# Gate's gelu in the mixer tile, a fifth FFN weight slot, other homes for early up slabs, first norms' roots on ScalarE

**Profiler page.** How to read it: one execution, slowest core, us unless ns; L and a number is a source line. 1 busy time by engine, 2 the same in 40 slices (tenths; PEclk the granted TensorE clock), 3 DMA queues, 4 the chain that set the end, 5 groups by cost and what they waited for, 6 DMA issues and landing times.

```text
span 1788.6 us, 35205 instructions; the slowest of 8 cores (1778.7 to 1788.6 us)
## 1 busy us (share of the span) xinstructions
PE 1682.6 (94%) x11456; PEld 849.3 (47%) x11456; DVE 1196.1 (67%) x2030; ACT 1012.2 (57%) x1363; POOL 414.9 (23%) x678
## 2 busy tenths in 40 slices
PE   4967999799999999999999999999999999999997
PEld 2434454355544555544444445445554555544443
DVE  2488975469573696837975497837967278775944
ACT  3676671167743588625763478435884477932601
POOL 4243522113220141202411051102411013111500
PEclk8978999999999999999999999999999999999999
DMA  9997779947873545537645545536445354444644
GB/s 196 244 230 178 152 167 198 230 144 151 238 212 130 180 142 200 166 130 233 216 158 195 177 166 211 176 133 199 164 168 200 119 181 143 175 156 150 230 147 141
DMA packets 110338, 318.69 MB, mean 178 GB/s; under 512 B 9680, under 2 KB 40656, under 8 KB 110160
## 3 DMA queue, kind: packets, MB, share of 16 engines
q1 hardware_dynamic: 75888, 275.43, 45.5%
q0 software_dynamic: 34272, 41.03, 14.6%
HBM read 288.11 MB, written 59.77 MB: 194 GB/s over the span
## 4 chain that ended last, share of the span: by engine, by line
PE 74%; DMA 11%; issue 5%; DVE 4%; ACT 3%; POOL 2%; DVEq 0%; ACTq 0%; POOLq 0%; SPq 0%
PE pb L842 38%; PE pb L860 24%; PE pb L1084 6%; PE pb L1042 4%; DMA ringF<-wslab 3%; DMA ringF<-w_up 2%; DMA ringA<-wslab 2%; DMA Va<-w_down 2%; PE pb L815 1%; DMA Va<-w_in 1%; DVE aT L949 1%; ACT raw L932 1%; ACT PT L1071 1%; DVE facc L949 1%; ACT aT L1195 1%
## 5 line engine op out<-in xcount | busy, mean ns | idle before, releaser
L842 PE MATMUL pb<-hT,ringF 128*128 128x512 bf16 x2880 | 666.9, 380 | 14.9 <-DMA ringF<-wslab 7.3
L842 PEld LDWEIGHTS pb<-hT,ringF 128*128 128x128 bf16 x2880 | 269.3, 98 | 326.4 <-issue 29.6
L1071 ACT ACTIVATE PT<-pb,prm 128x1024 bf16<-128x1024 f32 (+1 forms) x288 | 295.3, 1062 | 90.1 <-DVE pb L1064 35.9
L860 PE MATMUL pb<-ringF,aT 128*128 128x512 bf16 x1440 | 330.0, 379 | 7.9 <-DMA ringF<-w_down 3.8
L828 POOL TENSOR_TENSOR sm<-sm 128x1 f32<-128x1 f32 (+1 forms) x128 | 100.4, 787 | 682.2 <-DVE sm L825 657.7
L860 PEld LDWEIGHTS pb<-ringF,aT 128*128 128x128 bf16 x1440 | 137.0, 98 | 169.1 <-issue 14.8
L1219 DVE TENSOR_TENSOR xf<-pb,xf 128x512 f32<-128x512 f32 x192 | 131.8, 688 | 126.9 <-PE pb L860 124.4
L842 PE MATMUL pb<-hT,ringA 128*128 128x512 bf16 x832 | 199.4, 384 | 3.9 <-DMA ringA<-wslab 1.9
L1204 DVE TENSOR_TENSOR aT<-pb,aT 128x512 bf16<-128x512 f32 x192 | 131.1, 685 | 86.3 <-PE pb L842 82.0
L1084 PE MATMUL pb<-Va,PT 128*128 128x129 bf16 x2176 | 175.2, 221 | 6.0 <-DVE acp L877 2.4
L1084 PEld LDWEIGHTS pb<-Va,PT 128*128 128x128 bf16 x2176 | 145.2, 98 | 74.1 <-issue 23.5
(11 more groups left out here) (134 smaller groups left out, 1915.3 us busy)
## 6 DMA issues: line engine op xcount, KB each, us to landing
ringF<-wslab SPq DMA_DIRECT2D x242, 512.0 KB, 4.6
ringA<-wslab SPq DMA_DIRECT2D x88, 512.0 KB, 5.1
xr<-x SPq DMA_DIRECT2D x48, 512.0 KB, 6.6
x<-xr SPq DMA_DIRECT2D x32, 512.0 KB, 3.7
xf<-x SPq DMA_DIRECT2D x32, 512.0 KB, 9.9
out<-xf SPq DMA_DIRECT2D x32, 512.0 KB, 3.1
ringF<-w_up POOLq DMA_DIRECT2D x22, 512.0 KB, 9.9
wslab<-ringF SPq DMA_DIRECT2D x22, 512.0 KB, 7.4
```

The costliest lines, as they stand in the source:

```text
L842: last = e.matmul(bank(p), lhsT=w[:, kk, cc * 128:(cc + 1) * 128], rhs=src[:, hf * 4 + kk, :], start=(hf == 0 and kk == 0), stop=(hf == 1 ...
L860: last = e.matmul(bank(p), lhsT=src[:, k0 + hf * 4 + kk, t * 128:(t + 1) * 128], rhs=w[:, kk, :], start=(hf == 0 and kk == 0), stop=(hf == ...
L1071: last_exp = op("act", act_us(2 * wid, ptr=1), lambda e, s=s, pt=pt, wid=wid, h=h: e.activation(out=PT[:, pt.s, :, 0:wid], in_=psum[:, s.s ...
```

**Old kernel.**

| | us |
|---|---|
| median of 3 runs | 1798.54 |
| lowest and highest | 1798.39, 1802.28 |
| profiled execution, its own time | 1791.09 |
| span of its slowest core (core 2) | 1788.6 |
| spans of the eight cores | 1778.7 to 1788.6 |
| TensorE busy | 1682.6 (94%) |
| VectorE busy | 1196.1 (67%) |
| ScalarE busy | 1012.2 (57%) |
| Pool busy | 414.9 (23%) |
| mean granted TensorE clock, core 2 | 0.983 |

**Reference program.**

```python
def rms_norm(x, g, eps=EPS):
    x32 = x.astype(jnp.float32)
    y = x32 * lax.rsqrt(jnp.mean(x32 * x32, axis=-1, keepdims=True) + eps)
    return (y * g.astype(jnp.float32)).astype(x.dtype)

# reference(), x: (16, 2048, 1024) float32, one layer
h = rms_norm(x, norm1_g[l])
proj = h @ w_in[l]                                   # (1024, 2560)
lru_x, lru_gate, q, k, v = jnp.split(proj, ...)      # 512 columns each
lru_x = causal_dwconv(lru_x, lru_conv_w[l], lru_conv_b[l])      # width 4
lru_h = rg_lru(lru_x, ...)       # a = exp(-8 r softplus(-lam)); h_t = a h_{t-1} + u_t
out_a = jax.nn.gelu(lru_gate, approximate=True) * lru_h
# 4 heads, 2 softmax maps each, block-causal mask, relative bias
out_b = diff_attention(q, k, v, rel_bias, lam, diff_subln_g[l], lambda_init)
mixed = jnp.concatenate([out_a, out_b], axis=-1)
x = x + mixed @ w_out[l]                             # (1024, 1024)
h = rms_norm(x, norm2_g[l])
gate, val = jnp.split(h @ ffn_w_up[l], 2, axis=-1)   # (1024, 6144)
gate = causal_dwconv(gate, ffn_conv_w[l], ffn_conv_b[l])        # width 3
x = x + (jax.nn.gelu(gate, approximate=True) * val) @ ffn_w_down[l]   # (3072, 1024)
return rms_norm(x, final_norm_g)
```

**Patch.**

- The gelu of the gate projection is written to the first four of the mixer tile's eight parts (`mixTs[:, gi % 2, 0:4, :]`), and the recurrent branch multiplies it there in place. The tile `gg` (4 KB per partition) goes.
- `ringF` has five slots in place of four.
- In the first use, `up` slabs 0 and 1 (four half slabs) had fixed homes in `aT` and now go into ring slots. Half slabs (2, 0), (2, 1) and (3, 0) get fixed homes in `aT[:, 16:20]`, `aT[:, 12:16]` and `aT[:, 20:24]`.
- The roots of the first norms of groups 0 and 1 are computed as exp(-0.5 ln(mean + eps)) on ScalarE, in place of an addition on VectorE and a power on Pool. A one element exp at the start loads the table.
- The order of the input projections' slabs is V, K, Q, G, L (it was V, Q, G, K, L), the order of the first transfers is another, the first x tile goes by SyncE, and the priorities of the first groups are set anew.
- The scheduler's model holds a transfer on the Pool queue back until the eighth transfer before it has landed.

```diff
--- before.py
+++ after.py
@@ -180,6 +180,7 @@
         avail = {e: [] for e in engs}
         line = {"sp": 2.0, "pool": 0.0}
         line_t = 0.0
+        gone8 = []
         clock = {"w": 0, "warm": False, "busy": {}}
         cur_tab = None
         left = {}
@@ -228,6 +229,8 @@
                     t = n.ready + slack.get(e, 0.0)
                     if t < fe:
                         t = fe
+                    if n.dma and e == "pool" and len(gone8) >= 8 and gone8[-8] > t:
+                        t = gone8[-8]
                     if cb is not None and t > cb[0][0] + 1e-9 and n.pri >= cb[0][1]:
                         continue
                     sl = []
@@ -283,6 +286,8 @@
                         gone -= step
                 line[e] += n.dma / (262e3 if n.tag == "ldw" else RATE.get(n.tag, 370e3))
                 n.fin = max(t, line_t) + 2.2 + min(line[e] / PART[e], line[e] + line[other])
+                if e == "pool":
+                    gone8.append(n.fin)
                 free[e] = t + ((0.8 if n.tag == "ldw" else 0.5) if e == "pool" else 0.7 if n.tag == "ldw" else 0.45)
             elif e == "pe":
                 w = int(t / WIN)
@@ -527,7 +532,7 @@
     x1_d = nc.dram_tensor("x1", [ntok, D], F32).ap()
     wsl_d = nc.dram_tensor("wslab", [NSLAB, 128, 2048], BF16).ap()
 
-    NRA, NRF, NPT, NXR = 4, 4, 3, 5
+    NRA, NRF, NPT, NXR = 4, 5, 3, 5
     NSW = 2
 
     with ExitStack() as st:
@@ -546,10 +551,9 @@
         qTs = T("qT", [128, 2, 4, G], BF16)
         mixTs = T("mixT", [128, 2, 8, G], BF16)
         aT = T("aT", [128, 24, G], BF16)
-        gg = T("gg", [128, 4, G], BF16)
         bdw = T("bdw", [128, 2, 4, 128], BF16)
         ident = T("ident", [128, 128], BF16)
-        sm = T("sm", [128, 260], F32)
+        sm = T("sm", [128, 264], F32)
         xc = T("xc", [128, 2, G], F32)
         xcb = T("xcb", [128, G], BF16)
         thr = T("thr", [128, G], F32)
@@ -595,7 +599,7 @@
         def smalloc(name, n):
             SM[name] = (smn[0], n)
             smn[0] += n
-            assert smn[0] <= 260
+            assert smn[0] <= 264
             b_sm[name] = Buf(name)
 
         def smv(name, a=0, b=None):
@@ -604,7 +608,7 @@
 
         for name, n in [("lam", 1), ("neglam", 1), ("e1", 1), ("e2", 1), ("s1", 1), ("s2", 1), ("cneg", 4), ("nba", 4),
                         ("nbx", 4), ("c2neg", 4), ("subg2", 1), ("mhalf", 1), ("rs", 8), ("rs2n", 4), ("sso", 4),
-                        ("rstdo", 4), ("tmp4", 4), ("lq", 128), ("gate", 1)]:
+                        ("rstdo", 4), ("tmp4", 4), ("lq", 128), ("gate", 1), ("epsn", 1), ("warm", 1)]:
             smalloc(name, n)
         for kind in ("n1", "n2", "nf"):
             for par in range(2):
@@ -653,16 +657,15 @@
 
         def load_x(src_d, gi, t, tile, pool_, reads=(), **kw):
             v = VT(pool_)
-            v.ld = node({"pool": 1.0} if src_d is x_d and gi < 2 else {"sp": 0.1}, lambda e: e.dma_start(out=tile[:, v.s, :], in_=src_d[x_rows(gi, t), :]), reads=list(reads),
+            v.ld = node({"pool": 1.0} if src_d is x_d and gi < 2 and (gi, t) != (0, 0) else {"sp": 0.1}, lambda e: e.dma_start(out=tile[:, v.s, :], in_=src_d[x_rows(gi, t), :]), reads=list(reads),
                      writes=[v], dma=524288, tag="ldx", **kw)
             return v
 
         node({"sp": 0.1}, lambda e: e.dma_start(out=prm[:, 0:nsmall], in_=par_d[:, 0:nsmall]), writes=[b_prm],
              dma=nsmall * 512, tag="prm", pri=-9)
-        FIRST = ["x00", "s00", "x01", "s01", "x02", "x03", "s10", "s11", "x10", "x11", "x12", "x13", "s20", "s21", "stg",
-                 "s30", "s31", "prm", "s40", "s41"]
+        FIRST = ["x00", "s00", "x01", "s01", "x02", "x03", "s10", "s11", "s20", "s21", "prm", "x10", "x11", "x12", "x13", "s30", "s31", "stg", "s40", "s41"]
         QP = {k: -20 + 0.1 * i for i, k in enumerate(FIRST)}
-        x0 = [load_x(x_d, 0, t, xr, P_xr, pri=QP["x0%d" % t]) for t in range(NT)]
+        x0 = [load_x(x_d, 0, t, xr, P_xr, pri=QP["x0%d" % t] if t else -30) for t in range(NT)]
         stg_v = lambda: xf[:, stg_vt.s:stg_vt.s + 2, :].rearrange("p a b -> p (a b)")
         idn = Buf()
         node({"sp": 0.1}, lambda e: e.dma_start(out=stg_v()[:, 0:128], in_=stg_d[:, 0:128]), writes=[stg_vt, idn],
@@ -672,7 +675,10 @@
         ngfb = npar - D
         node({"pool": 1.0}, lambda e: e.dma_start(out=prm[:, nsmall:ngfb], in_=par_d[:, nsmall:ngfb]), writes=[b_prmb],
              dma=(ngfb - nsmall) * 512, tag="prm", pri=QP["prm"])
-        op("pool", 0.6, lambda e: e.memset(smv("mhalf"), -0.5), writes=[b_sm["mhalf"]], pri=-19.95)
+        op("pool", 0.6, lambda e: e.memset(smv("mhalf"), -0.5), writes=[b_sm["mhalf"]], pri=-40)
+        op("dve", 0.1, lambda e: e.memset(smv("epsn"), EPS), writes=[b_sm["epsn"]], pri=-40)
+        op("act", 0.2, lambda e: e.activation(out=smv("warm"), in_=smv("epsn"), func=AF.Exp), reads=[b_sm["epsn"]],
+           writes=[b_sm["warm"]], tab="E", pri=-40)
         op("pool", 0.6, lambda e: e.memset(Va[:, 0:8, :, 128:130], 1.0), writes=b_V[0:8])
 
         op("dve", 0.2, lambda e: e.tensor_copy(out=ident[:], in_=sv("ident")), reads=[idn, stg_vt], writes=[b_ident])
@@ -719,8 +725,8 @@
 
         hT_of = lambda gi: KT[:, 2:4, :, :].rearrange("p a b c -> p (a b) c") if gi == 1 else hT[:, :, :]
         b_hT_of = lambda gi: b_hT1 if gi == 1 else b_hT
-        gg_of = lambda gi: aT[:, 20:24, :] if gi == 1 else gg[:, :, :]
-        b_gg_of = lambda gi: b_aT[20:24] if gi == 1 else b_gg
+        gg_of = lambda gi: mixTs[:, gi % 2, 0:4, :]
+        b_gg_of = lambda gi: b_mixs[gi % 2][0:4]
         slabF = [ringF[:, i, :] for i in range(NRF)] + [
             Va[:, j:j + 4, :, :].rearrange("p a b c -> p (a b c)")[:, 0:2048] for j in (8, 12)]
         ringA_ = lambda i: ringA[:, i, :]
@@ -734,8 +740,8 @@
         fix = {("in", 4, 0): Fixed(b_aT[0:4], aT[:, 0:4, :]), ("in", 4, 1): Fixed(b_aT[4:8], aT[:, 4:8, :]),
                ("in", 1, 0): Fixed(b_aT[8:12], aT[:, 8:12, :]), ("in", 1, 1): Fixed(b_aT[12:16], aT[:, 12:16, :]),
                ("in", 2, 0): Fixed(b_V[8:12], slabF[4]), ("in", 2, 1): Fixed(b_V[12:16], slabF[5])}
-        for n_, key in enumerate((("up", 0, 0), ("up", 0, 1), ("up", 1, 0), ("up", 1, 1))):
-            fix[key] = Fixed(b_aT[4 * n_ + 4:4 * n_ + 8], aT[:, 4 * n_ + 4:4 * n_ + 8, :])
+        for n_, key in ((4, ("up", 2, 0)), (3, ("up", 2, 1)), (5, ("up", 3, 0))):
+            fix[key] = Fixed(b_aT[4 * n_:4 * n_ + 4], aT[:, 4 * n_:4 * n_ + 4, :])
         for f in fix.values():
             if len(f.ap.shape) == 3:
                 f.ap = f.ap.rearrange("p a b -> p (a b)")
@@ -822,12 +828,18 @@
                reads=[p, b_prm], writes=[b_dst[t]], tag="trE")
 
         def rstd(ssn, rsn, n, eps):
+            if rsn[:4] == "rsn1" and now[0] < 2:
+                op("act", 0.2, lambda e: e.activation(out=smv(ssn), in_=smv(ssn), func=AF.Ln, bias=smv("epsn"), scale=1.0),
+                   reads=[b_sm[ssn], b_sm["epsn"]], writes=[b_sm[ssn]], tab="E", tag="rstd", pri=-30)
+                op("act", 0.2, lambda e: e.activation(out=smv(rsn), in_=smv(ssn), func=AF.Exp, scale=-0.5),
+                   reads=[b_sm[ssn]], writes=[b_sm[rsn]], tab="E", tag="rstd", pri=-30)
+                return
             op("dve", 0.15, lambda e: e.tensor_scalar(out=smv(ssn, 0, n), in0=smv(ssn, 0, n), scalar1=eps, scalar2=None,
                                                       op0=ALU.add),
                reads=[b_sm[ssn]], writes=[b_sm[ssn]])
             op("pool", 1.0, lambda e: e.tensor_tensor(out=smv(rsn, 0, n), in0=smv(ssn, 0, n),
                                                       in1=smv("mhalf").to_broadcast([128, n]), op=ALU.pow),
-               reads=[b_sm[ssn], b_sm["mhalf"]], writes=[b_sm[rsn]], pri=-30 if rsn[:4] in ("rsn1",) and now[0] < 2 else None)
+               reads=[b_sm[ssn], b_sm["mhalf"]], writes=[b_sm[rsn]])
 
         MMC = 8 * 0.216
 
@@ -1011,7 +1023,7 @@
                 op("dve", 0.12, lambda e, c=c: e.tensor_copy(out=lstate[:, c:c + 1], in_=la2[:, G - 1:G]),
                    reads=[b_la2], writes=[b_lstate[c]], tag="lru")
                 op("pool", 1.2, lambda e, c=c: e.tensor_tensor(out=mixTs[:, gi % 2, c, :], in0=gg_of(gi)[:, c, :], in1=la2[:], op=ALU.mult),
-                   reads=[b_gg_of(gi)[c], b_la2], writes=[b_mixs[gi % 2][c]], tag="lru")
+                   reads=[b_la2], writes=[b_mixs[gi % 2][c]], tag="lru")
 
         def stage_G(gi, behind=(), visit=None, sl=None):
             pr = S_.pri
@@ -1254,10 +1266,10 @@
                 cum += n.alts.get("pe", 0.0)
             return out
 
-        ORDER = (4, 2, 1, 3, 0)
-        PAR = dict(WB=-3.900, V1=-7.271, Q1=-4.731, G1=-7.335, K1=-3.591, L1=-1.407, B0=-6.314, B0l=2.762, C0=-5.490, L0=-5.287, LL=1.219)
+        ORDER = (4, 3, 2, 1, 0)
+        PAR = dict(WB=-3.900, V1=-7.000, Q1=-5.000, K1=-6.000, G1=-4.000, L1=-0.990, B0=-5.700, B0l=3.629, C0=-4.500, L0=-4.000, LL=1.200, L1l=1.200)
```

(4 more changed lines are left out.)

**Predicted.** The prediction took TensorE's waits on float32 weight transfers to bound the start, with TensorE nearly always busy later. Gains of 4 + 3 + 2 + 2 = 11 us gave 1798.5 - 11 = 1787.5 us, range 1774 to 1801.

**Effect.** The edit hardly moved the run time (-0.23%).

The kernel after takes 1795.67 us and the kernel before 1800.86 us (medians of 20 runs each, side by side). Some executions of either kernel ran with one die at a clearly lower granted clock and took longer; every ratio here leaves them out. The ratio is 0.9977 (95% interval 0.9966 to 0.9988), so it is faster by 0.23%, 4.1 us of 1800, where 11 us were forecast.

What follows compares the result with a forecast made beforehand.

Steps and rivals of the forecast that it cites:

- leaving the Pool queue: Kernel start: norm roots on ScalarE no longer stand behind Pool's weight transfers; tile two's first matmuls about 7 us earlier.
- 4 us kept: Kernel start: the part of the roots' roughly 7 us earlier start expected to last; the rest was only lent.
- The hole from 105 to 150 us: Early stretch with TensorE busy 22.5 of 45 us; said to cost 22.5 us idle and about 8 us by clock.
- the next limit is the transfers: From 105 to 150 us: transfers, at DMA share 1.05 to 1.11, take back most of the early start.
- 3 us in this hole: From 105 to 150 us: gain from the new order moving work in and the fifth slot letting weights be fetched later.
- 4 + 3 + 2 = 9 us: Gains before the steady part: 4 us roots, 3 us in the 105 to 150 us stretch, 2 us near 330 us.
- 2 us for the steady part: From 450 to 1700 us: a fifth slot may remove 2 us of the 7.3 us idle behind ringF.
- the second stretch of transfers: Float32 transfers near 330 us: a gain of 2 us was counted there.
- The strongest way to the other side: New placing delays group 1's attention or up slabs; 105 to 150 us idle grows by half; about 1805 us; slower 0.17.

**Why the forecast was half right: faster, but by 4 us and not by 11.**

**The main cause.** The kernel is faster because ScalarE now does six of the exponentials of group 0's attention before the gate's eight gelus, where all gelus came first. The attention of group 0 is a chain over ScalarE and VectorE that the out projection waits for; it ends 9.9 us earlier (155.4 to 145.5 us). With the gelus forced ahead again in the kernel after, and nothing else edited (the scheduler lays out the rest anew around such a constraint), the kernel was 0.64% slower than before (ratio 1.0064), and the out projection started at 164.7 us. With the six exponentials held ahead and the roots put back on Pool the ratio was 0.9955 (95% interval 0.9933 to 0.9978), and the out projection started at 145.4 us. The first of these two is slower than the kernel before, where the gelus came first as well, so the rest of the new order pays only together with this one. The exponentials first in the kernel before were not tried.

**The roots on ScalarE.** The forecast took their leaving the Pool queue for the cause of an early start, some 7 us for tile two, with 4 us kept. The start is early (tile two's scaling at 14.26 us, 24.69 before), but that was the wrong cause. With the roots back on Pool the start is as early as after (20 us of TensorE work by 40.7 us, after 39.9, before 48.6), since the new list of Pool's transfers lets them through. Group 0's roots alone, in the old order, gave a ratio of 1.0003, and both groups' roots in the old order 1.0082. So the 4 us have no ground in these runs. What the place of the roots does in this change is indirect: with them gone from ScalarE and no constraint set, the scheduler placed the first gelu after four exponentials in place of six, its rule then finished all gelus first, the next exponential began 36 us after the fourth had ended, and the ratio was 1.0031.

**The hole from 105 to 150 us.** This is the step whose mechanism failed: "the next limit is the transfers", read from a DMA share of 1.05 to 1.11. In those 45 us TensorE waited in the kernel before for the exponentials (9.1 us) and for VectorE (5.2 us before the transposes of a finished head, 3.5 us before the recurrent branch), and for no DMA directly; VectorE was busy 39.5 of 45 us. The fourth float32 half slab of `w_up` had landed at 121.0 us and the first up matmul ran at 183.1 us. Most of what filled the DMA engines was not yet wanted. Transfers had a hand only through Pool, which stood 2.6 us idle for one before the recurrent branch. With the same weights to fetch, the order on ScalarE moved the out projection by 19 us: from 145.5 to 164.7 us with the roots on ScalarE, and from 145.4 to 164.2 us with them on Pool. So the attention chain decided more than bytes did, and the change moved it by 10 us where the forecast allowed "3 us in this hole".

**What was kept.** The forecast summed 4 + 3 + 2 = 9 us up to some 340 us, and 2 us for the steady part. This is where the sum came out too large: by the two traces the lead was 9.8 us at 80 us of work, but 7.7 at 160, 4.7 at 180 and 2.6 at 450 us. The traced execution of the kernel before was 9 us faster than its usual one, so 2.6 may be too low. Two places where it is lost can be read off. At the hole the granted clock is 0.50 for 30.7 us on end (23.9 us before), so work done there runs at 1.2 GHz. And at the FFN's gelus of group 0 TensorE waits 4.71 us for `aT` (VectorE, behind the gelus), where the kernel before waits 1.66 us, and its next 16 matmuls take 6.14 us in place of 3.61, at the lower clock. The timeline there, in the kernel after:

```profile
224.65 3.63 PE L854 MATMUL pb<-hT,xf 128*128 128x512 bf16 x16
232.98 6.14 PE L854 MATMUL pb<-hT,xf 128*128 128x512 bf16 x16 [4.71 <-DVE aT L1216]
...
```

These two make 3.0 + 2.5 us, more than the 3.0 us lost between 160 and 180 us of work; what gave some of it back was not traced. At 250 us of work the lead is 6.2 us again, so what is missing at 450 us is lost behind that, in many small pieces; that the float32 transfers of `w_down` take it (last landing 338.7 us before, 335.4 after) was not tested. So the second stretch of transfers, where 2 us of gain were forecast, shows none in these traces.

**The fifth slot.** Forecast 2 us in the steady part. Between 450 and 1600 us of work, three runs with five slots take 1148.4 to 1148.8 us, three with four slots 1152.5 to 1153.4 us, and the kernel before 1152.7: by the traces the slot is worth 4 to 5 us there, twice the forecast. The totals do not show it: with four slots and all else as after the change the kernel took 1795.7 and 1793.8 us, 7 us under the kernel before on that chip (1802.0 us), as much as with five slots and the roots on Pool. Two runs are too few to say more. The kernel after shows 1151.0 us, from 1147.0 to 1149.0 us on its cores 5 to 7 and from 1153.1 to 1158.6 us on cores 0, 1 and 3. The difference between these cores is the clock, which follows, and it hides part of the slot's gain, since the slowest core counts.

**A lower clock on four cores.** In the trace of the kernel after, cores 0 to 3 lose 11 to 14 us to stretches of 15.1 us at a granted clock of 0.8125, and cores 4 to 7 lose none. In all 18 runs that count, the mean granted clock of cores 0 to 3 was the lower one, and the slowest of them took 1792.9 us in the median against 1786.1 us for the slowest of cores 4 to 7. The time is that of the slowest core, so this die costs up to some 7 us, as much as the forecast missed by. With the roots on Pool and the same order the kernel showed no such difference between the dies, on another chip, and gained 8 us (0.9955). How much of the missing 7 us is this clock, and how much the lost lead, is not separated.

**The strongest way to the other side,** delays from the new placing, did not come about: the fourth half slab of `w_up` landed at 122.0 us after 121.0 before, both more than 50 us ahead of use, and the out projection of group 1 starts at 360.3 us after 364.2.

**What to carry to other kernels.**

A full DMA need not be a DMA limit: look at which wait ends last, and at how long landed data lies unused, before a hole is put down to transfers. When two users of ScalarE need different tables, which of them goes first can matter far more than the load of 1.28 us: put first the one at the head of the longest chain. Where a scheduler decides such an order by its own rules, state it as a constraint, since small edits elsewhere (here, where a 128x1 root runs) can turn it and cost 0.5%.

**What the runs showed of the hardware.**

The Trainium skill ("ScalarE: Activation LUTs", Rules for kernel authors) advises to group by table set and "do all of one set before switching". Both orders here do so for the gelus, and the number of loads up to 100 us is the same, three in each of these traces; which group goes first moved the ratio from 0.9955 and 0.9977 to 1.0064. The better order even cuts the exponentials in two, six ahead of the gelus and the rest behind them.

In the trace of the kernel after, cores 0 to 3 show a granted clock of 0.8125 for stretches of 15.1 us, four or five to a core, at nearly the same times on all of them; cores 4 to 7 show none. Busy time by stretch, core 3 and then core 7:

```profile
core 3: us, PE busy (x) PEld busy (x) DVE busy (x) ACT busy (x) POOL busy (x), PEclk, DMA share, GB/s
884.00:897.00 13.00, 13.00 (x55) 5.41 (x55) 6.97 (x12) 10.34 (x8) 1.63 (x2) 0.81 0.93 320
...
core 7: us, PE busy (x) PEld busy (x) DVE busy (x) ACT busy (x) POOL busy (x), PEclk, DMA share, GB/s
884.00:897.00 13.00, 12.85 (x88) 6.24 (x86) 8.74 (x14) 10.76 (x12) 0.59 (x2) 1.00 0.53 158
```

Each costs 15.1 x 0.1875 = 2.8 us, so 11 to 14 us a core. In 16 of the 18 runs that count the slowest core was one of these four, and in all 18 their mean granted clock was lower than that of cores 4 to 7 (median 0.977 against 0.983). The trace of the kernel before and those of all six experiments, one of them (roots on Pool) with five slots and the same early order, show no such stretch. It is then not a trait of the change alone, and by the mean clocks it lasted through the whole measurement. Whether the kernel before had it in the runs beside is not on record by core; its median there, 1799.2 us, is not above the 1802.0 and 1802.5 us that it takes on the chips of the experiments, where its two dies are alike, so nothing speaks for it. What brought it stays open.
